# Experts for up to 32 tokens: gate and up side by side in one bank, and one weight slot filled by transfers of 120 and 8 rows

**Trace summary.** How to read it: one execution, slowest core, us unless ns; L and a number is a source line. 1 busy time by engine, 2 the same in 40 slices (tenths; PEclk the granted TensorE clock), 3 DMA queues, 4 the chain that set the end, 5 groups by cost and what they waited for, 6 DMA issues and landing times.

```text
span 1888.6 us, 28344 instructions
## 1 busy us (share of the span) xinstructions
PE 1778.0 (94%) x11337; PEld 1307.8 (69%) x11338; DVE 483.9 (26%) x1052; ACT 276.5 (15%) x567; POOL 353.6 (19%) x215
## 2 busy tenths in 40 slices
PE   7999999999999999999999989989999998999896
PEld 4888788778888788888885857565554443444443
DVE  1595535310000286322322001102100100101101
ACT  2104433010000210534011000000000100000001
POOL 2807241569998000000000000000000000000000
PEclk8999999999999999999989999979999999999999
DMA  9745464367765444445458979898998999999994
GB/s 397 259 156 201 151 232 139 129 251 281 266 246 194 177 145 152 134 145 168 178 208 365 416 286 401 346 419 350 418 414 337 412 421 417 419 418 418 416 421 178
DMA packets 86831, 541.92 MB, mean 287 GB/s; under 512 B 8752, under 2 KB 21072, under 8 KB 21840
## 3 DMA queue, kind: packets, MB, share of 16 engines
q1 hardware_dynamic: 67824, 490.24, 65.7%
q0 software_dynamic: 5760, 41.95, 6.0%
q10 hardware_dynamic: 13024, 6.82, 1.2%
HBM read 537.89 MB, written 1.08 MB: 285 GB/s over the span
## 4 chain that ended last, share of the span: by engine, by line
PE 84%; DMA 7%; issue 3%; SPq 2%; DVE 2%; ACT 2%; ACTq 0%; DVEq 0%
PE ps L799 22%; PE ps L1247 12%; PE ps L876 8%; PE ps L893 8%; PE ps L1395 6%; PE ps L1286 6%; PE ps L900 4%; PE ps L1416 3%; PE ps L1325 3%; DMA sq<-in_moe_units 3%; SPq L597 2%; DMA aring<-in_moe_units 2%; DMA misc<-in_moe_units 1%; PE ps L1357 1%; DMA proj<-in_ada_units 1%
## 5 line engine op out<-in xcount | busy, mean ns | idle before, releaser
L799 PE MATMUL ps<-hT,ring 128*128 128x256 f32 x1984 | 438.0, 382 | 1.0 <-ACT hT L1518 1.0
L799 PEld LDWEIGHTS ps<-hT,ring 128*128 128x128 f32 x1984 | 376.7, 191 | 56.1 <-issue 5.1
L701 POOL TENSOR_TENSOR aring<-aring,ccol 128x2048 f32<-128x2048 f32 x40 | 144.5, 3612 | 208.8 <-DVE scan L1941 65.8
L707 POOL TENSOR_TENSOR aring<-aring 128x1024 f32<-128x1024 f32 x80 | 151.3, 1892 | 6.3
L893 PE MATMUL ps<-hT,ring 128*128 128x256 f32 x672 | 146.7, 379 | 0.0
L1247 PE MATMUL ps<-ring,hT 128*64 128x256 f32 (+2 forms) x1152 | 131.7, 364 | 7.8 <-issue 5.6
L893 PEld LDWEIGHTS ps<-hT,ring 128*128 128x128 f32 x672 | 127.0, 190 | 16.9
L1247 PEld LDWEIGHTS ps<-ring,hT 128*64 128x64 f32 (+2 forms) x1152 | 75.0, 133 | 59.5 <-issue 37.9
L2286 DVE TENSOR_TENSOR proj<-proj,ps 128x256 f32<-128x256 f32 (+2 forms) x28 | 14.6, 521 | 352.5 <-PE ps L1247 352.5
L1926 DVE SCALAR_TENSOR_TENSOR misc<-cpad,par,misc 128x256 f32<-128x256 f32 x240 | 102.7, 507 | 0.0
L876 PE MATMUL ps<-proj,ring 128*128 128x256 f32 x384 | 83.2, 379 | 0.0
(11 more groups left out here) (399 smaller groups left out, 1969.0 us busy)
## 6 DMA issues: line engine op xcount, KB each, us to landing
ring<-in_moe_units SPq DMA_DIRECT2D x144, 1024.0 KB, 19.4
ring<-in_dense_units SPq DMA_DIRECT2D x121, 1024.0 KB, 5.0
aring<-in_moe_units SPq DMA_DIRECT2D x48, 1024.0 KB, 18.8
proj<-in_moe_units SPq DMA_DIRECT2D x48, 1024.0 KB, 20.2
aring<-in_ada_units POOLq DMA_DIRECT2D x40, 1024.0 KB, 6.6
extra<-in_moe_units SPq DMA_DIRECT2D x24, 1024.0 KB, 18.2
scan<-in_moe_units SPq DMA_DIRECT2D x24, 1024.0 KB, 21.2
misc<-in_moe_units SPq DMA_DIRECT2D x24, 1024.0 KB, 21.6
```

The costliest lines, as they stand in the source:

```text
L701: last = g.tensor_tensor(w, w, ccol[:, :].unsqueeze(2).broadcast_to([P, KT, 256]), ALU.mult)
L707: last = g.tensor_tensor(dst, w[:, 0:half_k, :], w[:, half_k:2 * half_k, :], ALU.add)
L799: last = mm(ps[:, n % 2, j * SEQ:(j + 1) * SEQ], wide(s)[:, k, j * P:(j + 1) * P], hT[:, k, :], start=(k == 0), stop=(k == KT - 1))
```

**Starting point.**

| | us |
|---|---|
| three runs, median (lowest to highest) | 1888.92 (1885.01 to 1889.63) |
| span of the profiled execution | 1888.6 |
| TensorE matmuls busy in it | 1778.0 (94%) |
| VectorE, ScalarE, GpSimd busy | 483.9, 276.5, 353.6 |
| moved by all transfers | 541.92 MB, mean 287 GB/s |

**Task.**

```python
def _swiglu(h, wg, wu, wd):
    return (jax.nn.silu(h @ wg) * (h @ wu)) @ wd

def _moe(h, router_w, router_b, wg, wu, wd):
    ...
    for e in range(N_EXPERTS):
        out = out + gates[..., e:e + 1] * _swiglu(h, wg[e], wu[e], wd[e])
    return out
```

**Patch.** The gate product takes the first two column tiles and the up product the other two, both in one bank of two that alternate by group, each tile with the full sum over the input rows. A tile takes every second block of 32 hidden columns. SiLU writes the gate half to the partitions of the up half, two products write the hidden values in blocks of 32 by 32, and VectorE transposes these blocks. The sum and turn on TensorE is gone. A group now counts the first half of its gate unit after the first half of the input, and the other three units at its end. The seventh slot (number 6) is filled by two transfers, of rows 0 to 119 and of rows 120 to 127; its semaphore counts 32 for each fill.

```diff
@@ -51,6 +51,7 @@
 GD, GE = FFN_DENSE // 256, FFN_EXPERT // 512
 UNITS = 6 * GE
 EXP_SLOTS = 14
+SHORT_SLOT, SHORT = 6, 120
 ROUND = ((0, 4), (1, 3), (0, 3), (1, 2), (2, 4), (1, 2), (2, 3), (3, 7))
 RANK_AT = (0, 6, 2, 5, 1, 3, 4)
 MEMBERS = 1 + max(member for member, _ in ROUND)
...
@@ -594,8 +594,9 @@
                 slot = (piece.first_unit + u) % EXP_SLOTS
                 kind, i, h = piece_units(piece.groups)[u]
                 unit = expert_units().index((kind, piece.start + i, h))
-                sp.dma_start(eslot[slot], moe_units[ds(expert, 1), unit].rearrange("e p n -> p (e n)")
-                             ).then_inc(efull[slot], 16)
+                rows = moe_units[ds(expert, 1), unit].rearrange("e p n -> p (e n)")
+                for part in ((slice(0, SHORT), slice(SHORT, P)) if slot == SHORT_SLOT else (slice(0, P),)):
+                    sp.dma_start(eslot[slot][part, :], rows[part, :]).then_inc(efull[slot], 16)
 
             for u in range(EXP_SLOTS):
                 if u < ADA_SLOTS:
...
@@ -1179,8 +1180,9 @@
 
                 def arrived(key):
                     stream = piece.first_unit + AT[key]
+                    landed = 32 if stream % EXP_SLOTS == SHORT_SLOT else 16
                     pe.wait_ge(efull[stream % EXP_SLOTS],
-                               p * (16 * (MEMBERS * UNITS // EXP_SLOTS)) + 16 * (stream // EXP_SLOTS + 1))
+                               p * (landed * (MEMBERS * UNITS // EXP_SLOTS)) + landed * (stream // EXP_SLOTS + 1))
                     return stream % EXP_SLOTS
 
                 def token_step(half):
...
@@ -1315,36 +1317,19 @@
 
                 def quarter_rows(n):
 
-                    def product(kind, g, bank):
+                    def gate_and_up(g):
+                        if g >= 2:
+                            pe.wait_ge(ehm_s, S0 + g - 1)
                         for h in range(2):
-                            tokens_ready(kind, g, h)
-                            w = cols4(arrived((kind, g, h)))
+                            tokens_ready("g", g, h)
+                            sides = [cols4(arrived((kind, g, h))).rearrange("p k (m c r) -> p k c m r", c=2, r=n)
+                                     for kind in "gu"]
                             for k in range(4):
-                                for c in range(2):
-                                    r0 = n * (2 * (k % 2) + c)
-                                    last = mm(ps[r0:r0 + n, bank, 0:SEQ], xg[:, 4 * h + k, 0:n],
-                                              w[:, k, SEQ * c:SEQ * (c + 1)],
-                                              start=(h == 0 and k < 2), stop=(h == 1 and k >= 2))
-                            last.then_inc(unit_s, 1)
-
-                    def gate(g):
-                        if g:
-                            pe.wait_ge(esil_s, S0 + g)
-                        product("g", g, 0)
-
-                    def up(g):
-                        if g:
-                            pe.wait_ge(ehm_s, S0 + g)
-                        product("u", g, 1)
-
-                    def sum_and_turn(g):
-                        pe.wait_ge(esil_s, S0 + g + 1)
-                        pe.wait_ge(ehm_s, S0 + g + 1)
-                        for part, c0 in ((silx, 0), (hst, P)):
-                            for j in range(2):
-                                last = mm(ps[:, 4 + g % 2, c0 + 2 * j * n:c0 + 2 * (j + 1) * n],
-                                          part[:, g % 2, j * P:(j + 1) * P], stk2[:, :], start=True, stop=True)
-                        last.then_inc(eht_s, 1)
+                                for tile in range(4):
+                                    dst = ps[n * tile:n * (tile + 1), g % 2, 0:SEQ].rearrange("p (m r) -> p m r", r=n)
+                                    last = mm(dst, xg[:, 4 * h + k, 0:n], sides[tile // 2][:, k, tile % 2, :, :],
+                                              start=(h == 0 and k == 0), stop=(h == 1 and k == 3))
+                            last.then_inc(unit_s, 1 + 2 * h)
 
                     def down_quarter(g):
                         y_bank_free(g)
...
@@ -1354,27 +1339,23 @@
                             for i in range(2):
                                 for c in range(2):
                                     r0 = n * (2 * c + i)
-                                    last = mm(ps[r0:r0 + n, 2, :], hmt[:, g % 2, (2 * i + h) * n:(2 * i + h + 1) * n],
+                                    last = mm(ps[r0:r0 + n, 2, :], hmt[:, g % 2, (2 * h + i) * n:(2 * h + i + 1) * n],
                                               w[:, i, 512 * c:512 * (c + 1)],
                                               start=(g == 0 and h == 0), stop=(g == GS - 1 and h == 1))
                             last.then_inc(unit_s, 1)
 
                     if finish:
-                        sum_and_turn(GS - 1)
                         down_quarter(GS - 1)
                         pe.sem_inc(wgu_s, 3 * GS)
+                        pe.sem_inc(eht_s, GS)
                         return None
-                    pe.wait_ge(stk_s, 1)
-                    gate(0)
-                    up(0)
+                    gate_and_up(0)
                     end_group(0)
                     for g in range(1, GS):
-                        if g == GS - 1:
+                        mid_group(g)
+                        if g == GS - 1 and GS != 3:
                             pe.addr_align(256, offset=0, max_nops=0)
-                        gate(g)
-                        sum_and_turn(g - 1)
-                        mid_group(g)
-                        up(g)
+                        gate_and_up(g)
                         if g == 1:
                             after = count_after(pe, piece, p)
                         end_group(g)
...
@@ -1693,24 +1674,17 @@
                         act.wait_ge(unit_s, E0 + AT["d", g - 2, 1] + 1)
                     a_(hmt[:, g % 2, 0:width], ps[:, 4 + g % 2, 0:width], ACT.Copy).then_inc(ehte_s, 1)
 
-                def part_copy(g):
-                    act.wait_ge(unit_s, E0 + AT["g", g, 1] + 1)
+                def quarter_silu(g):
+                    act.wait_ge(unit_s, E0 + AT["u", g, 1] + 1)
                     if g >= 2:
-                        act.wait_ge(eht_s, S0 + g - 1)
-                    a_(silx[:, g % 2, 0:SEQ], ps[:, 0, 0:SEQ], ACT.Copy).then_inc(esil_s, 1)
-
-                def quarter_silu(g):
-                    act.wait_ge(eht_s, S0 + g + 1)
-                    a_(hmt[:, g % 2, 512:512 + P], ps[:, 4 + g % 2, 0:P], ACT.Silu).then_inc(qsil_s, 1)
+                        act.wait_ge(ehm_s, S0 + g - 1)
+                    a_(silx[HALF:P, g % 2, 0:SEQ], ps[0:HALF, g % 2, 0:SEQ], ACT.Silu).then_inc(esil_s, 1)
 
                 if n == QUARTER:
-                    part_copy(0)
-                    for g in range(1, GS):
-                        part_copy(g)
-                        quarter_silu(g - 1)
+                    for g in range(GS):
+                        quarter_silu(g)
                         if g == 1:
                             after = count_after(act, piece, p)
-                    quarter_silu(GS - 1)
                     act.sem_inc(wsil_s, 4 * GS)
                 elif n <= P:
                     width = 4 * n
...
@@ -2294,30 +2266,28 @@
 
                 def quarter_hidden(n):
 
-                    def part_copy(g):
-                        dve.wait_ge(unit_s, E0 + AT["u", g, 1] + 1)
-                        if g >= 2:
-                            dve.wait_ge(eht_s, S0 + g - 1)
-                        v.tensor_copy(hst[:, g % 2, 0:SEQ], ps[:, 1, 0:SEQ]).then_inc(ehm_s, 1)
+                    def blocks(side):
+                        return side.rearrange("p (b u r) -> p u b r", u=2, r=n)
 
                     def hidden(g):
-                        dve.wait_ge(qsil_s, S0 + g + 1)
+                        silu, up = blocks(silx[HALF:P, g % 2, 0:SEQ]), blocks(ps[HALF:P, g % 2, 0:SEQ])
+                        dve.wait_ge(esil_s, S0 + g + 1)
+                        for u in range(2):
+                            last = v.tensor_tensor(hst[HALF * u:HALF * (u + 1), g % 2, 0:P].rearrange(
+                                "p (b r) -> p b r", r=n), silu[:, u], up[:, u], ALU.mult)
+                        last.then_inc(ehm_s, 1)
+                        dve.wait_ge(ehm_s, S0 + g + 1)
                         if g >= 2:
                             dve.wait_ge(unit_s, E0 + AT["d", g - 2, 1] + 1)
-                        v.tensor_tensor(hmt[:, g % 2, 0:P], hmt[:, g % 2, 512:512 + P], ps[:, 4 + g % 2, P:2 * P],
-                                        ALU.mult).then_inc(ehte_s, 1)
-
-                    part_copy(0)
-                    end_group(0)
-                    for g in range(1, GS):
-                        hidden(g - 1)
+                        v.transpose(hmt[:, g % 2, 0:P], hst[:, g % 2, 0:P]).then_inc(ehte_s, 1)
+
+                    for g in range(GS):
                         mid_group(g)
```

(5 more changed lines are left out.)

**Outcome.** Change in run time: +6.6%.

| | before | after |
|---|---|---|
| median (lowest to highest), us | 1888.09 (1885.01 to 1889.63) | 2014.03 (2008.18 to 2019.34) |
| ratio, 95% interval | | 1.0662 [1.0641, 1.0683] |
| span of the profiled execution, us | 1888.6 | 2017.5 |

The account below looks back on a forecast made before the run. Many-token forms were taken as bound by TensorE, the form for up to 32 tokens by weight transfers. 1889 - 9.6 (TensorE work removed) - 8 (split transfers) = 1871 us, range 1852 to 1889.

Parts of the forecast that it names:

- The step that failed: Filling one slot by 120 and 8 rows lets the other engines end the transfer stretch sooner, gaining 8 us.
- The other half of that step: The engine lagging by about 10 us is left out of 120 rows, cutting its load some 25 us of 370.
- The turn taken off TensorE: In the form for up to 32 tokens, four matmuls go, 1.03 us a group; 9.6 us in all.
- two pieces of three groups: Pieces that run into TensorE-bound ones, each saving about 4.3 us: 2 x 1.03 plus 2.2 at its end.
- 1 us more: Saving from one group of another piece in the form for up to 32 tokens.
- The other side: Lagging engine takes the eight rows; transfer-bound stretches lose a hundredth, 8 us; TensorE gain drowns in waits: 1897 us; slower 0.07.

**Why the prediction was wrong.**

**The main cause.** The one weight slot of fourteen (number 6) that is filled by transfers of 120 and 8 rows makes all of the loss: with the new form and every slot filled by 128 rows the kernel took 1887.14 us, with the split 2014.03 us. While that slot is filled, all traffic falls to about half, 201 GB/s against 418. For a load of half a unit the runs show what matters: into which partitions it goes. With half of that slot's unit loaded into partitions 32 to 95, and the rest left out, the kernel took 1866.25 us; with as many bytes into partitions 0 to 63 it took 1934.16 us. (Which rows of the unit are read from HBM differs along with the partitions, and no run parts the two.) The Trainium skill (SBUF — State Buffer, "Door 1: The DMA port swizzle (why `[64,N]` ≈ `[32,N]`)") says that partitions 0 to 63 reach only 8 of SBUF's 16 ports for transfers, as many as partitions 0 to 31. The runs agree: the half that lies on both sides of partition 64 keeps a mean of 413 GB/s from 1500 to 1800 us, the half on one side has 375 and dips to between 226 and 293 once in a rotation of the slots.

**120 rows touch both halves of SBUF and still halve the rate.** The counts on the slot's semaphore show how they are dealt: fifteen landings for 120 rows and eight for 8 rows, with one count at issue for each of the two, and sixteen landings for 128 or 64. With the transfer of 120 rows alone, the other 8 left out, the kernel took 1988.25 us, and in one of its slow spells, 1384 to 1390 us, the transfers ran at 201 to 225 GB/s; so the long transfer makes 101 us of the loss. By the Trainium skill (DMA: Bandwidth & Descriptors, "The descriptor swizzle") each engine of a 128-row transfer writes one port of its own, taking two groups of four rows; the steady packets of whole-unit loads, 309 to 322 ns, fit that. If fifteen engines instead take eight successive rows each, two engines at a time meet at a port, which would give the half rate that is seen. Which rows an engine takes appears in no trace here, so this last link is argued, not shown.

**The step that failed.** The prediction counted bytes for each engine: one transfer engine lags by about 10 us at the end; leave it out of 120 rows, and its load falls by a fourteenth, for a gain of 8 us. The count of engines was right, fifteen landings. What failed is that the fifteen would go on at their speed: the rate fell to 201 GB/s during the fills, and the split took 127 us where it was to give 8. The other half of that step failed too, as the lagging engine was not left out. From the tenth fill of that slot to the last, the last two of its 23 landings come within 0.4 us of each other, and 7 to 23 us after the other 21; the slots before and after it have one such late landing each. So one engine lags, and it has rows of both transfers: dealt evenly, 9 rows of the unit where it had 8. Landings bear no engine's name, so whether it is the engine that lagged before is not shown. It was alone at the end again, with a share of 0.07 of the transfers busy at 1984 to 1990 us, where before 0.05 was left at 1868 to 1870.

**The loss is larger than the slow unit.** Half a rate on one unit of 1 MB costs about 2.5 us at 418 GB/s; the split costs 127 / 24 = 5.3 us for each of the slot's 24 fills, and two even halves by rows, 2009.45 us, cost as much. A likely reason, not shown by a run of its own, is that the engines do not reach the slot together, so that the slow spell lasts as long as any of them is in it, four to ten us. From first to last landing of one fill, in us, slots 2 to 8, in the eighth fill (the counts at issue left aside):

```
before              5.2  5.2  5.2  5.2  5.2  5.2  5.2
rows 32 to 95       4.5  4.6  4.6  4.6  4.6  4.6  4.6
rows 0 to 63        5.3  5.4  7.9  8.2  8.1  6.2  6.2
120 and 8 rows      6.7  7.0  9.0 11.9 10.6 16.1 14.0
```

The spread grows two slots ahead of slot 6, when the first engines are already in it, and it reaches some 25 us later in the run. Engines out of step are not the cause by themselves, as the kernel before shows: at its last fills the landings spread over 16.5 us, and the transfers still ran at 423 GB/s (1845 to 1850 us).

**The turn taken off TensorE.** The new form drops the matmuls that sum and turn the parts. The prediction gave this 9.6 us: 4.3 us in each of two pieces of three groups, and 1 us more. Measured alone the form gives 0.9994 [0.9983, 1.0005], between 3 us gained and 1 us lost. The chain of waits with the form alone, from the first group of the piece before the 64-token form to that form's start:

```profile
1297.16 3.59 PE ps L1330 x64
...
1313.73 3.45 PE ps L1330 x64
1317.18 1.72 PE ps L1342 x16
1318.90 4.32 issue
1323.22 3.52 PE ps L1342 x16
1326.74 2.26 issue
1329.00 1.10 PE ps L1249 x7
```

The turns are gone, but the piece takes 1329.00 - 1297.16 = 31.84 us where it took 1333.46 - 1303.20 = 30.26 before. The hidden values are ready in time, as forecast: their transpose ends at 1318.78 us, before the previous down product does. But the last down product, forecast to follow that one at once, starts only after 4.32 us in which TensorE waits for nothing that the profile shows; before, the turn, SiLU and product filled 2.22 us there. The product itself took 3.52 us against 1.92: when TensorE had stood still from 1318.90 us on, the granted clock was 0.50 from 1323.08 to 1326.49 us. The stretch of the product with the form alone, then before (the clock stands third from the end):

```profile
1323.22:1326.74 3.52, 3.52 (x16) 0.60 (x16) 0.00 (x0) 0.00 (x0) 0.00 (x0) 0.54 1.01 410
...
1329.50:1331.42 1.92, 1.92 (x16) 0.42 (x16) 0.98 (x2) 0.00 (x0) 0.00 (x0) 1.00 1.05 410
```

The granted 0.50 is the lower of the clock's two levels, 1.2 GHz. So two turns of 1.03 us were saved, and 2.1 us of waiting and 1.6 us of slower product were added. The other such piece ended on a transfer of 19.63 us, from 1125.88 to 1145.55, so it gave its time to the wait for weights. What makes the 4.32 us is open. The changed kernel with the split has 4.36 us at the same product, and the kernel before has 4.33 us of the same kind at 1128.63 us, behind an earlier down product.

**The other side.** The prediction saw that the lagging engine might be among those that take the eight rows, as it was, and that the split could then slow every stretch bound by transfers. It priced this at a hundredth of some 800 us. From 1000 to 1850 us the measured loss of rate is (396 - 346) / 396 = 13%, as all packets slow down while the slot is filled, whatever load they belong to. The range of 1852 to 1889 us had no room for it.

**What to carry to other kernels.**

A balance of bytes is worth little if the cut slows the packets: here a load of all 128 partitions could be cut by columns for at most some 5 us of 1887 (1891.79 us), and cutting it by rows cost 6%. A busy share of 0.97 to 1.0 says nothing on the rate (0.99 at 201 GB/s, 1.04 at 418), so read the GB/s beside it, in slices short enough to see spells. And one slow transfer in fourteen slowed its neighbours while it was in flight, so its price was not its own length. Before counting on an engine to be left out of a transfer, look at the landings: here the late one was in both.

**What the runs showed of the hardware.**

- While one load of 64 rows into partitions 0 to 63 was in flight, the rate of the whole queue fell to about half, also for the loads of whole units before and after it: packets of 8 KB took some 600 ns in place of 309 to 322 ns. With 64 rows at partitions 32 to 95 this did not happen (a mean of 413 GB/s).
- One engine of sixteen lagged in loads of 128 rows as well: in the last fills before, its landing came 8 us after the fifteenth, and the sixteen spread over 16.5 us. What holds it back was not tried.
- A stop of 4.32 us on TensorE was followed by 3.41 us at a granted clock of 0.50, and the product in them took 3.52 us in place of 1.92.
